# Part of two out projections is moved into the last steps of the attention mixers ahead of them

## The diff under test

In the mixer's last steps (`drain`, 0 to 6) ScalarE and VectorE split slices 0 to 3 of the finished columns, tokens of tiles 0 to 3 first (`half` 0), those of tiles 4 to 7 in the last steps. TensorE makes all three products of tiles 0 to 3 with weight slices 0 to 3, in PSUM banks 0 to 3, between its other work of steps 1 to 6: 48 products of 128x512 in each mixer. The out projections split only slices 4 to 7, and for slices 0 to 3 make only the products of tiles 4 to 7; nothing is taken from the sum.

```diff
@@ mixer, PE
+                def out_high(m, ks):
+                    for k in ks:
+                        pe.wait_ge(core.split.sem, core.split.at(ITEMS + k + 1))
+                        pe.wait_ge(core.hi_done.sem, core.hi_done.at(k + 1))
...
+                        rows = plain_tokens(t_hi, k, m)
+                        nc.tensor.matmul(core.ps[:, m, :], rows, ahead.hi[:, k], start=(k == 0), stop=False)
+                        nc.tensor.matmul(core.ps[:, m, :], rows, ahead.lo[:, k], start=False, stop=False)
+                def out_low(m, ks):
+                    for k in ks:
+                        pe.wait_ge(core.lo_done.sem, core.lo_done.at(k + 1))
+                        nc.tensor.matmul(core.ps[:, m, :], plain_tokens(t_lo, k, m), ahead.hi[:, k], start=False, stop=False)
                     if a and not filling:
                         score(a)
+                    if drain == 1:
+                        out_high(0, (0, 1))
+                    if drain == 3:
+                        out_high(3, (0, 1))
+                    if drain == 4:
+                        out_high(3, (2, 3))
+                        out_low(3, (0, 1))
+                    if drain == 5:
+                        out_high(1, (2, 3))
+                        out_low(1, (0, 1))
+                    if drain == 6:
+                        out_high(2, (0, 1))
+                        out_low(1, (2, 3))
                     if b and not filling:
                         turn(b)
...
+                    if drain == 4:
+                        out_low(3, (2, 3))
+                        out_high(1, (0, 1))
                     a = at("out")
...
+                    if drain == 1:
+                        out_high(0, (2, 3))
+                        out_low(0, (0, 1))
+                    if drain == 3:
+                        out_low(0, (2, 3))
                     a = at("fold")
...
+                    if drain == 6:
+                        out_high(2, (2, 3))
+                        out_low(2, range(4))
@@ mixer, ACT: out_high(k, half) = high part of slice k, 512 tokens
+                    if drain == -1:
+                        out_high(0, 0)
+                        out_high(1, 0)
+                    if drain == 0:
+                        out_high(2, 0)
+                    if drain == 1:
+                        out_high(3, 0)
+                    if drain == 4:
+                        out_high(0, 1)
+                    if drain == 5:
+                        out_high(1, 1)
+                        out_high(2, 1)
+                    if drain == 6:
+                        out_high(3, 1)
@@ mixer, DVE: out_low(k, half) = low part, at the end of each step
+                    if drain == 0:
+                        out_low(0, 0)
+                        out_low(1, 0)
+                    if drain == 1:
+                        out_low(2, 0)
+                    if drain == 2:
+                        out_low(3, 0)
+                    if drain == 5:
+                        out_low(0, 1)
+                    if drain == 6:
+                        for k in (1, 2, 3):
+                            out_low(k, 1)
@@ out_and_gate (mixer_out alike), ACT, DVE and PE
-                for k in range(KT):
+                for k in range(RING, KT):
                     act.activation(t_hi[:, k], unsplit[:, k], ACT.Copy).then_inc(core.hi_done.sem, 1)
...
-                    if k == 0:
-                        pe.wait_ge(core.hi_done.sem, core.hi_done.at(1))
-                        for m in range(TILES):
-                            high_products(ps[:, m, :], 0, m, True)
-                    pe.wait_ge(core.lo_done.sem, core.lo_done.at(k + 1))
-                    for m in range(TILES):
-                        last = product(ps[:, m, :], k, m, False, k == KT - 1) if k else low_product(ps[:, m, :], 0, m, False)
+                    pe.wait_ge(core.lo_done.sem, core.lo_done.at(RING + k + 1))
+                    for m in range(TILES // 2 if k < RING else 0, TILES):
+                        last = product(ps[:, m, :], k, m, k == 0, k == KT - 1)
```

More of the change, by code:

```diff
@@ L357, in add @@
                         dve.tensor_tensor(X[:, m, cols], core.ps[:, m, :], X[:, m, cols], ALU.add).then_inc(core.acc_used_dve.sem, 1)
-                for k in range(KT):
-                    dve.wait_ge(core.hi_done.sem, core.hi_done.at(k + 1))
+                for k in range(RING, KT):
+                    dve.wait_ge(core.hi_done.sem, core.hi_done.at(RING + k + 1))
                     dve.tensor_tensor(t_lo[:, k], unsplit[:, k], t_hi[:, k].bitcast(F32), ALU.subtract).then_inc(core.lo_done.sem, 1)
@@ L389, in _ @@
                         pe.wait_ge(core.split.sem, core.split.at(c * KT + k + 1))
-                        if c == 0 and k == 0:
-                            pe.wait_ge(core.hi_done.sem, core.hi_done.at(1))
-                            for m in range(TILES):
-                                high_products(m, 0, 0)
                         if c == 0:
-                            pe.wait_ge(core.lo_done.sem, core.lo_done.at(k + 1))
+                            pe.wait_ge(core.lo_done.sem, core.lo_done.at(RING + k + 1))
                         if c and k == 0:
@@ L399, in _ @@
                                 context.turn(pe, t, ps[:, 2 * t:2 * t + 2, :])
-                        for m in (range(TILES) if k or c == 0 else (4, 5, 6, 7, 0, 1, 2, 3)):
+                        for m in (range(TILES // 2, TILES) if c == 0 and k < RING else range(TILES) if k else (4, 5, 6, 7, 0, 1, 2, 3)):
                             if c and k == 0:
@@ L406, in _ @@
                                     pe.wait_ge(core.n_columns_dve.sem, core.n_columns_dve.at(KT))
-                            if c or k:
-                                high_products(m, k, s)
+                            high_products(m, k, s)
                             last = nc.tensor.matmul(ps[:, m, :], plain_tokens(t_lo, k, m), weights.hi[:, s], start=False, stop=(k == KT - 1))
@@ L416, in mixer_out @@
     for c, n in ((core.raw0, 16 * CHUNKS), (core.raw1, 16 * CHUNKS), (core.split, KT * CHUNKS), (core.high, KT * CHUNKS), (core.ready2, 16),
-                 (core.split_used, (KT - 1) * CHUNKS), (core.acc, TILES * CHUNKS), (core.acc_used_dve, TILES * CHUNKS), (core.hi_done, KT),
-                 (core.lo_done, KT)):
+                 (core.split_used, (KT - 1) * CHUNKS), (core.acc, TILES * CHUNKS), (core.acc_used_dve, TILES * CHUNKS), (core.hi_done, KT + RING),
+                 (core.lo_done, KT + RING)):
         c.passed(n)
@@ L722, in mixer @@
     SHARED = groups[0].shared
+    HALF_T = TILES // 2 * P
     def made(each, i, of_keys=1):
@@ L1032, in turn @@
                         nc.tensor.transpose(kbank, z[:, a.q, QUAD * HD:UCOLS], core.ident[:]).then_inc(core.kq_turned.sem, 1)
+                def out_high(m, ks):
+                    for k in ks:
+                        pe.wait_ge(core.split.sem, core.split.at(ITEMS + k + 1))
+                        pe.wait_ge(core.hi_done.sem, core.hi_done.at(k + 1))
+                        if k == 0 and m == 0:
+                            pe.wait_ge(core.acc_used_act.sem, core.acc_used_act.at(ITEMS + 1))
+                        elif k == 0 and m == 3:
+                            pe.wait_ge(core.kq_out_dve.sem, core.kq_out_dve.at(ITEMS))
+                        elif k == 0:
+                            pe.wait_ge(core.least.sem, core.least.at(4 * ITEMS + 4))
+                        rows = plain_tokens(t_hi, k, m)
[5 more added lines that the diff above has]
+                        nc.tensor.matmul(core.ps[:, m, :], plain_tokens(t_lo, k, m), ahead.hi[:, k], start=False, stop=False)
                 def step(pe, at, t, i, u, more):
                     filling = isinstance(i, int) and i in (LAG["turn"], LAG["score"])
+                    drain = i - ITEMS if isinstance(i, int) else None
                     a, b, p = at("score"), at("turn"), at("project")
@@ L1107, in _, with out_high @@
                 act.activation(extra[:, 0, 1], core.ones[:, 0:QUAD], ACT.Exp)
+                def out_high(k, half):
+                    if k == 0:
+                        act.wait_ge(core.acc.sem, core.acc.at(ITEMS))
+                        made_by = core.heads_out if SHARED else core.turned_used
+                        act.wait_ge(made_by.sem, made_by.at(2 * TILES + 1))
+                    cols = slice(half * HALF_T, (half + 1) * HALF_T)
+                    act.activation(t_hi[:, k, cols], columns[:, k, cols], ACT.Copy).then_inc(core.hi_done.sem, 1)
                 def step(act, at, t, i, u, more):
+                    drain = i - ITEMS if isinstance(i, int) else None
                     a = at("fold")
@@ L1199, in _, with out_low @@
                 dve.wait_ge(core.links_dve.sem, core.links_dve.at(NG))
+                def out_low(k, half):
+                    cols = slice(half * HALF_T, (half + 1) * HALF_T)
```

(19 more changed lines are left out.)

## What the kernel has to compute

```python
def first_block(x, ...):                       # DEPTH = 2: mixer_a, then mixer_b
    h = rmsnorm(x, norm_a[idx])
    y = mixer_a(h, w_in_a[idx], q_gain_a[idx], k_gain_a[idx], sinks_a[idx], cos, sin)
    x = x + y @ w_out_a[idx]
    ...
    y = mixer_b(h, w_in_b[idx], q_gain_b[idx], k_gain_b[idx], cos, sin)
    x = x + y @ w_out_b[idx]

def mixer_a(h, w_in, q_gain, k_gain, sinks, cos, sin):
    q, k, v, gate = jnp.split(h @ w_in, [nq, nq + nk, nq + 2 * nk], axis=-1)
    q, k = partial_rope(rmsnorm(q, q_gain), cos, sin), partial_rope(rmsnorm(k, k_gain), cos, sin)
    o, _ = banded_attention(q, k, v, A_WINDOW - 1, sink=sinks)
    return o.reshape(b, s, BRANCH_WIDTH) * jax.nn.silu(gate)
# mixer_b: three dilated groups, weighed by their softmax sums, then the same gate
```

## Where the time went without the edit

| | |
|---|---|
| time, median of 3 | 3397.25 us |
| span of the profiled execution (its own time) | 3395.0 us |
| TensorE (PE) busy | 3295.9 us, 97% |
| VectorE (DVE) busy | 2052.7 us, 60% |
| ScalarE (ACT) busy | 1642.6 us, 48% |
| GpSimd (POOL) busy | 1395.5 us, 41% |
| modulation products, VectorE, line 2925 | 96 of 1624 ns; 51.8 us idle ahead of them, 44.5 of it for their weights from memory |
| first mixer's out projection, first split | 340.67 us (line 3068) |
| second mixer's out projection, first split | 1270.68 us (line 342) |

### Profiler output for the unedited kernel

One profiled execution on the slowest core, in us unless ns is written; L12 is line 12 of the kernel. 1 busy time (PEld: TensorE's weight loads), 2 busy tenths in 40 slices (PEclk: granted clock), 3 DMA queues, 4 the chain that ended last, 5 costly groups with the idle time before them and its releaser, 6 DMA issues. The chain is left out here.

```text
span 3395.0 us, 56731 instructions
## 1 busy us (share of the span) xinstructions
PE 3295.9 (97%) x18165; PEld 2842.4 (84%) x18165; DVE 2052.7 (60%) x4209; ACT 1642.6 (48%) x3846; POOL 1395.5 (41%) x1778
## 2 busy tenths in 40 slices
PE   8999999999999989999999999999999899999999
PEld 7887788999999988778998878888787778888787
DVE  7456773444666667547887566565347766565335
ACT  3566216557566761426665643333244743333333
POOL 6564544555667865213334334443002244443000
PEclk9999999999999999999999999999999899999999
DMA  8211772111222126300001222222464122222464
GB/s 306 71 32 46 285 280 82 45 35 55 64 61 65 60 67 257 114 1 25 0 0 37 107 79 82 76 90 81 145 221 149 50 75 92 75 86 87 141 199 161
DMA packets 111984, 338.26 MB, mean 100 GB/s; under 512 B 11793, under 2 KB 40385, under 8 KB 102978
## 3 DMA queue, kind: packets, MB, share of 16 engines
q1 hardware_dynamic: 111810, 336.12, 28.3%
HBM read 274.18 MB, written 61.10 MB: 99 GB/s over the span
## 5 line engine op out<-in xcount | busy, mean ns | idle before, releaser
L2184 PE MATMUL ps<-down_high,hidden_high 128*128 128x512 f32 x688 | 269.2, 391 | 7.1 <-DVE hidden_low L2051 4.3
L2185 PE MATMUL ps<-down_low,hidden_high 128*128 128x512 f32 x688 | 268.0, 390 | 0.0
L2186 PE MATMUL ps<-down_high,hidden_low 128*128 128x512 f32 x688 | 268.0, 389 | 0.0
L2120 PE MATMUL ps<-columns_combined,up_high_even 128*128 128x512 f32 (+1 forms) x648 | 248.7, 384 | 11.0 <-DVE columns_combined L4230 2.7
L2049 DVE TENSOR_TENSOR down_low<-down_raw,down_high 128x1024 fp32r<-128x1024 f32 x86 | 108.6, 1263 | 247.5 <-ACT down_high L1962 247.4
L2121 PE MATMUL ps<-columns_combined,up_high_even 128*128 128x512 f32 (+1 forms) x648 | 247.6, 382 | 0.0
L2122 PE MATMUL ps<-columns_combined,up_low_even 128*128 128x512 f32 (+1 forms) x648 | 247.5, 382 | 0.0
L2120 PE MATMUL ps<-columns_combined,up_high_odd 128*128 128x512 f32 x616 | 240.3, 390 | 4.4 <-DVE gates L2057 4.4
L2121 PE MATMUL ps<-columns_combined,up_high_odd 128*128 128x512 f32 x616 | 240.4, 390 | 0.0
L2122 PE MATMUL ps<-columns_combined,up_low_odd 128*128 128x512 f32 x616 | 240.3, 390 | 0.0
L1148 ACT ACTIVATE masked_then_probs<-masked_then_probs,unit_rows 128x256 f32<-128x256 f32 (+1 forms) x512 | 229.0, 450 | 22.2 <-DVE sink_term L1236 20.8
(11 more groups left out here) (473 smaller groups left out, 9892.9 us busy)
## 6 DMA issues: line engine op xcount, KB each, us to landing
mod_weights<-in_w_mod SPq DMA_DIRECT2D x48, 1024.0 KB, 6.3
up_raw<-in_w_up SPq DMA_DIRECT2D x44, 1024.0 KB, 4.8
down_raw<-in_w_down SPq DMA_DIRECT2D x88, 512.0 KB, 3.6
hidden_columns<-hidden SPq DMA_DIRECT2D x44, 512.0 KB, 2.6
hidden_columns<-hidden_columns SPq DMA_DIRECT2D x88, 256.0 KB, 3.9
w_unit_raw<-in_w_in_b SPq DMA_DIRECT2D x22, 768.0 KB, 4.4
x_kept<-x SPq DMA_DIRECT2D x24, 512.0 KB, 2.8
group_rows<-unit_rows SPq DMA_DIRECT2D x64, 132.0 KB, 1.8
```

The lines of the kernel that those rows point to most:

```text
L2120: nc.tensor.matmul(out, a_hi, z_hi, start=(start and k == 0 and first == 0), stop=False, **again)
L2184: nc.tensor.matmul(out, h_hi[to][:, t], down_hi[to][:, cols], start=begin, stop=False)
L2185: nc.tensor.matmul(out, h_hi[to][:, t], down_lo[to][:, cols], start=False, stop=False)
L2186: last = nc.tensor.matmul(out, h_lo[to][:, t], down_hi[to][:, cols], start=False, stop=(end and to == self.slot(h, f, s)))
```

## Timing with the edit

Change in run time: +0.17%.

| | before | after |
|---|---|---|
| time, median of 20 runs each | 3396.68 us (3394.20 to 3401.61) | 3402.52 us (3400.11 to 3406.33) |
| ratio | | 1.0017, 95% interval 1.0011 to 1.0023 |
| span of the profiled execution | 3395.0 us | 3401.3 us |

A forecast was written before the change was run, and what follows sets the result against it. The prediction took TensorE to bound the projections. In us, 21.7 (products) + 4 (split wait, low clock) - 5 - 2 (longer ends) - 7 (additions) leaves about 11.5 gained: 3386 us, range 3377 to 3394.

The forecast's parts named there:

- Bound by TensorE: Both out projections: TensorE sets their time, busy 54.17 of 55.00 us and 64.65 of 66.00.
- the 10.9 us that 48 products take: Each out projection: 48 products at about 0.226 us leave it, gaining 10.9 us each, 21.7 in all.
- The additions' price: Projections' second halves: TensorE waits for VectorE's additions behind modulation products, costing 4 us in the first, 3 in the second.
- The longer ends: Mixers' ends: products hold up the chain, 4 us plus 1 for VectorE's splits in the first, 2 in the second.
- the half clock: Second mixer's end: long products may lift TensorE's clock of 0.50, so only 2 us were taken off there.
- the wait for the first split: Start of each out projection: removing this wait and the low-clock start gains another 2 us at each place.
- The way named for the other side: Blocks and modulation loads begin later, additions hold TensorE for all gained, longer ends put 5 us on top: 3402 us.

## Looking back

### Why the prediction was wrong

**The main cause.** The change took over 10 us of TensorE's work out of the first half of the first out projection, but another chain set the length of that half, and the change delayed its start. The chain: SyncE's loads, issued when the projection's block starts, VectorE's modulation products on these weights, and behind them VectorE's first addition into the residual, which frees the banks for the second half. This addition came 46.7 us after the first load before the change and 45.5 us after it. The block itself started 6.6 us later, since the mixer's end had become that much longer. TensorE finished its part at 382.6 and stood 13.12 us, with the DMA engines at 410 GB/s. When modulation products and loads were reordered so that neither the additions nor the last weight slices stood behind most of them, the changed kernel took 3389.84 us and the kernel before, reordered alike, 3398.57. Unreordered they took 3402.52 and 3396.68. The same change is thus worth minus 8.7 or plus 5.8 us, by whether this chain holds TensorE.

**"Bound by TensorE" was wrong, and this is the step that failed.** The prediction counted the 10.9 us that 48 products take as gained in each projection, less some waiting, since it took the projections as bound by TensorE: busy 54.17 of 55.00 us in the first. That showed only that TensorE had no slack, not that the others had any. In the same trace VectorE made the first addition at 387.33, behind ten products the first of which had waited 7.93 us for its weights, and TensorE waited 0.83 us for that addition. Two chains ended there together, and shortening one of them could not move the end. Shortening only the other did not move it either: with the additions put ahead of most products, and the loads ordered to suit, the kernel before took 3399.23 us.

**The additions' price was mis-sized.** The prediction saw that the additions stand behind 16 modulation products and took off 4 us of waiting for it in the first projection. It let the products run from a fixed 351 us at 1.62 us each. They started at 357.37, VectorE waited 8.83 and 2.68 us for weights among them, and TensorE's wait was 13.12 us. It also cost the clock: TensorE started again at half clock and needed 399.62 - 395.69 = 3.9 us for nine products instead of 9 x 0.23 = 2.1. So 6.6 us of later start, 1.1 less to the first addition and 1.8 of clock make 7.3; measured at the block's last gate function were 7.2.

**The longer ends were sized nearly right in the first mixer, too small in the second.** Expected were 5 us for the first, measured 6.6. The chain of score, minimum, exponent and transpose has TensorE in it at each step, and products put ahead of its next link delay that link: in one step scores followed 1.77 us after the transposes instead of 0.37. With the splits moved and none of the products, the block started 2.2 us later; so about 2 us are the splits' and 4 the products'. In the second mixer 2 us were expected, in the hope that the products would lift the half clock there, and 5.0 measured (34.0 in place of 29.0 us from the last projection product to the block); 3.4 of them come with the splits alone. The half clock stayed: 0.51 from 1265 to 1270.

**The second mixer and its projection gained 1.6 us of the 10.9 taken out.** Some 3 us of waiting were expected there and it became 7.92 us, again for additions behind products whose weights came from memory (VectorE stood 11.41 us ahead of one, for which the trace names no cause, and 2.01 us for weights). With the change in the second mixer alone the kernel took 3394.04 us, 0.9990 of before. Why reordering did not bring more there was not tried out. The traces point to one more chain that ends at the same moment: before, TensorE waited 1.35 us for ScalarE's columns of the context, and with the change and both reorderings 5.66 us for the same columns.

```profile
1325.23 3.25 PE L3361 MATMUL ps<-identity,context_rows 128*128 128x128 f32 x16 [7.92 <-DVE x L357]
```

```profile
1317.85 0.76 PE L383 MATMUL ps<-w_hi,hT_hi 128*128 128x512 f32 x1 [5.66 <-ACT context_rows L3371]
```

**What was right.** 48 products do leave each projection, and the wait for the first split went from 2.45 to 0.45 us. The way named for the other side (later blocks, later loads, additions that hold TensorE for all that was gained, 3402 us) is what happened at the first projection. That its 3402 us are also what was measured is in part luck: the second projection gained 1.6 us, and 2.2 us of the profiled difference lie at the opening. The measured ratio, 1.0017, lies within 0.2%, to which the prediction gave 0.23. The trace of before held the row that decides it: the first addition, and what a product ahead of it had waited for.

The profiled spans agree: 6.3 us lost up to the second mixer's last projection product, 1.6 gained from there to the second projection's last addition, 0.6 gained behind it make 4.1, inside the interval of the medians (1.0011 to 1.0023, which is 3.7 to 7.8 us). The rest of the two spans' difference is 2.2 us at the opening, where the kernels are alike.

The Trainium skill's page "DMA: Bandwidth & Descriptors", section "Where 436 GB/s comes from", gives 435 GB/s as the ceiling of the ports into SBUF, and about 358 as what binds transfers from device memory. This trace agrees with the first as an upper bound (410 GB/s from 383 to 395) and lies above the second; the measurement decides, and with a busy share of 1.02 the DMA engines had no idle time left there.

### What to carry to other kernels

Before work is taken from a busy engine, look at the end of its stage for what else arrives there: if another engine's last operation came at the same moment, and its chain began with a load that starts with the stage, the stage is as long as that chain, whatever the busy share says. Work moved ahead of a stage's boundary must not delay that boundary, or its loads must not hang on it. And a hole in a chain that runs through an engine can take only as much as fits before the next link of that chain is ready.

### What was not expected of the hardware

VectorE and GpSimd were both slower side by side. After the change the six modulation products that began between 377.68 and 383.94 us took 1.22 to 1.23 us each, while GpSimd stood idle until 385.38; most products of the same shape beside GpSimd's weight splits took 1.62 to 2.30 us (not all: the one at 387.85 took 1.23 us, though GpSimd was busy beside most of it). Before the change all ten products ahead of the first addition ran beside such splits, 18.6 us in a row. GpSimd's splits show the same: 0.61 and 1.29 us from 369.93 to 374.67, when VectorE was waiting for weights, and 1.60 and 2.08 beside VectorE's products.
